# Moving the split-weight buffers and activations of a kernel's tail to other SBUF offsets

## The edit

Each of the three split buffers of the tail is now seen through two sets of tensors: `wh`/`wl` for halves that stream, and `wh_keep`/`wl_keep` for halves whose weights stand, which begin 8 words later. All streamed ones begin at a multiple of 64 words, all standing ones at 8 beyond one. The high and low parts are no longer neighbours: of buffer 0 the high part lies in the old ring space (TAIL) and the low part in the space behind the working areas (HOLE, now 48832). The fourth buffer and the FFN's activations (`actTh`, `actTl`, `sil`, `prod`) move by 40 words, to 32576, also a multiple of 64. `wifp` moves by 40 words. `split_half` picks the set by the kind of unit; all instructions, their shapes, their order and their waits are the same.

```diff
@@ -328,21 +328,31 @@
         m_h = area("m_h", REST + 10496, FF_E)
         g2b = area("g2b", REST + 11008, D)
 
-        HOLE = REST_END - 2 * HALF
-        spl_at = [(TAIL, TAIL + HALF), (TAIL + 2 * HALF, TAIL + 3 * HALF), (HOLE, HOLE + HALF)]
-        wh = [area(f"wh{i}", spl_at[i][0], HALF, dt=F32R) for i in range(SPLITS)]
-        wl = [area(f"wl{i}", spl_at[i][1], HALF, dt=F32R) for i in range(SPLITS)]
-        wh.append(area("wh_extra", REST, HALF, dt=F32R))
-        wl.append(area("wl_extra", REST + HALF, HALF, dt=F32R))
+        PAGE, SKEW = 64, 8
+        EVEN = REST + (TAIL - REST) % PAGE
+        HOLE = TAIL + -(-(REST + 16296 - TAIL) // PAGE) * PAGE
+        NEXT = PAGE + HALF
+        stream_at = [(TAIL, HOLE), (TAIL + NEXT, TAIL + 2 * NEXT), (HOLE + NEXT, HOLE + 3 * HALF)]
+        keep_at = [(h + SKEW, l + SKEW) for h, l in stream_at[:2]] + [(HOLE + SKEW + 2 * HALF, HOLE + SKEW + 3 * HALF)]
+        assert HOLE >= REST + 16296 and HOLE + SKEW + 4 * HALF <= REST_END
+        assert TAIL + 2 * NEXT + SKEW + HALF <= TAIL + 4 * HALF
+
+        def split_areas(name, ats):
+
+            return [[area(f"w{p}_{name}{i}", at[q], HALF, dt=F32R) for i, at in enumerate(ats)]
+                    for q, p in enumerate("hl")]
+
+        wh, wl = split_areas("stream", stream_at + [(EVEN, EVEN + HALF)])
+        wh_keep, wl_keep = split_areas("keep", keep_at)
         hTh = area("hTh", TAIL + 4 * HALF, KD, T, dt=F32R)
         hTl = area("hTl", TAIL + 5 * HALF, KD, T, dt=F32R)
         assert TAIL + 6 * HALF <= TAIL_END
 
-        actTh = area("actTh", REST, NF, T, dt=F32R)
-        actTl = area("actTl", REST + 5632, NF, T, dt=F32R)
-        sil = area("sil", REST + 11264, 2, NB)
-        squares_of = area("squares_of", REST + 11264, NT, D)
-        prod = area("prod", REST + 12288, 2, NB)
+        actTh = area("actTh", EVEN, NF, T, dt=F32R)
+        actTl = area("actTl", EVEN + 5632, NF, T, dt=F32R)
+        sil = area("sil", EVEN + 11264, 2, NB)
+        squares_of = area("squares_of", EVEN + 11264, NT, D)
+        prod = area("prod", EVEN + 12288, 2, NB)
 
         def by_gate(b, tt=None):
 
@@ -362,11 +372,11 @@
         wsT = area("wsT", REST + 12808, SG, P)
         gain_sg = area("gain_sg", REST + 13320, D)
         gain_sb = area("gain_sb", REST + 14344, D)
-        wifp = area("wifp", REST + 13320, KD, 2, P, dt=F32R)
+        wifp = area("wifp", REST + 13360, KD, 2, P, dt=F32R)
         wifh, wifl = wifp[:, :, 0, 0:2 * MH], wifp[:, :, 1, 0:2 * MH]
         small = area("small", REST + 15496, 800)
         mT = small[0:MH, 536:536 + T]
-        assert REST + 15496 + 800 <= HOLE
+        assert EVEN + 13312 <= REST + 13360 and REST + 13360 + 2048 <= REST + 15496
         gT = small[0:2 * MH, 168:168 + T]
         hm = hn
         spatial_stat = small[:, 144:148].rearrange("p (a n) -> p a n", a=NT)
@@ -611,12 +621,16 @@
             return flat[:, i * HALF:(i + 1) * HALF]
 
         def split_half(h, part):
-            unit, flat = units_b[halves[h][0]], part[split_buffer(h)]
+
+            unit, b = units_b[halves[h][0]], split_buffer(h)
+            kept = wh_keep if part is wh else wl_keep
+            if unit[0] == "in" and unit[1:] != (1, 0):
+                return kept[b].rearrange("p (k w n) -> p k w n", k=KD, w=2)
             if unit[0] == "in":
-                return flat.rearrange("p (k w n) -> p k w n", k=KD, w=2)
+                return part[b].rearrange("p (k w n) -> p k w n", k=KD, w=2)
             if unit[0] == "mix" and unit[1] in ("q", "k"):
-                return flat.rearrange("p (k n) -> p k n", k=KD)
-            return flat
+                return kept[b].rearrange("p (k n) -> p k n", k=KD)
+            return part[b]
 
 
         EARLY_QKV, EARLY = 12, 16
```

## The program it belongs to

```python
def swiglu(x, w_in, w_out):
    gate, up = jnp.split(x @ w_in, 2, axis=-1)
    return (jax.nn.silu(gate) * up) @ w_out

def second_block(x, ...):
    x = x + 0.5 * swiglu(rmsnorm(x, ffn1_norm_g), ffn1_w_in, ffn1_w_out)    # 1024 -> 2*2816 -> 1024
    xn = rmsnorm(x, mix_norm_g)
    proj = xn @ w_mix_in            # q, k, v, o, gates, z, gate_m, gate_s
    ...
    x = x + merged @ w_mix_out
    x = x + 0.5 * swiglu(rmsnorm(x, ffn2_norm_g), ffn2_w_in, ffn2_w_out)
    return rmsnorm(x, final_norm_g)
```

## The kernel as it stood

| what | value |
|---|---|
| median of 3 runs | 1249.92 us |
| the profiled execution's own time | 1247.39 us |
| its span | 1245.7 us |
| PE busy, share of the span | 1061.7 us, 85% |
| PEld (weight loads, overlap PE) | 801.2 us, 64% |
| DVE busy | 511.2 us, 41% |
| ACT busy | 402.6 us, 32% |
| chain that ended last | PE 70%, DMA 23%, DVE 3%, ACT 2% |
| of it L2113, L2114, L2115 | 17% each |

### One profiled run, no edit

The page is one execution under the profiler, slowest core; times in us unless marked ns, Lnnn a source line. Parts: engine busy times, 40 slices in busy tenths (PEclk is TensorE's granted clock), DMA queues, the critical chain, the costliest instruction groups (busy, mean ns, idle before and its releaser), DMA issues.

```text
span 1245.7 us, 16272 instructions
## 1 busy us (share of the span) xinstructions
PE 1061.7 (85%) x7140; PEld 801.2 (64%) x7140; DVE 511.2 (41%) x609; ACT 402.6 (32%) x486; POOL 42.0 (3%) x70
## 2 busy tenths in 40 slices
PE   6999999655656473738799999999999999999998
PEld 3996694322212130313299998889888778999986
DVE  3544641210202020202065454466744886555543
ACT  2435732000000000000164444355645435434432
POOL 1001200000000000000010000000000310000000
PEclk9999999887878786969899999999999999999999
DMA  9898899999999999999996555456545346555520
GB/s 365 296 408 324 300 369 392 428 427 427 428 429 427 429 426 428 428 424 420 401 299 196 165 183 203 155 199 212 185 154 177 125 171 220 177 166 198 202 103 34
DMA packets 111521, 358.15 MB, mean 288 GB/s; under 512 B 8388, under 2 KB 56152, under 8 KB 96856
## 3 DMA queue, kind: packets, MB, share of 16 engines
q1 hardware_dynamic: 109816, 353.63, 73.5%
q10 hardware_dynamic: 1632, 3.45, 0.9%
HBM read 356.01 MB, written 1.05 MB: 287 GB/s over the span
## 4 chain that ended last, share of the span: by engine, by line
PE 70%; DMA 23%; DVE 3%; ACT 2%; issue 1%; SPq 1%; POOL 0%; DVEq 0%; ACTq 0%
PE psum L2113 17%; PE psum L2115 17%; PE psum L2114 17%; DMA ring<-in_moe_w_down_dram 7%; DMA spare<-in_moe_w_gate_dram 5%; DMA ring<-in_moe_w_up_dram 5%; PE psum L2401 4%; PE psum L2441 3%; DMA spare<-in_moe_w_down_dram 3%; DMA spare<-in_moe_w_up_dram 2%; DMA ring<-in_ada_w_dram 2%; PE psum L2388 2%; PE psum L2430 1%; PE psum L2347 1%; PE psum L2165 1%; PE psum L2449 1%
## 5 line engine op out<-in xcount | busy, mean ns | idle before, releaser
L1674 DVE TENSOR_TENSOR wl<-ring,wh 128x2048 fp32r<-128x2048 f32 x99 | 227.2, 2302 | 220.9 <-ACT wh L1127 220.7
L1127 ACT ACTIVATE wh<-ring 128x2048 fp32r<-128x2048 f32 x99 | 189.2, 1916 | 282.3 <-PE psum L2115 281.4
L2113 PE MATMUL psum<-hTh,wh 128*128 128x256 f32 x800 | 226.3, 283 | 0.6 <-DVE hTl L1697 0.6
L2114 PE MATMUL psum<-hTl,wh 128*128 128x256 f32 x800 | 225.8, 282 | 0.0
L2115 PE MATMUL psum<-hTh,wl 128*128 128x256 f32 x800 | 225.6, 282 | 0.0
L2113 PEld LDWEIGHTS psum<-hTh,wh 128*128 128x128 f32 x800 | 152.5, 191 | 0.9 <-issue 0.8
L2115 PEld LDWEIGHTS psum<-hTh,wl 128*128 128x128 f32 x800 | 152.5, 191 | 0.0
L2114 PEld LDWEIGHTS psum<-hTl,wh 128*128 128x128 f32 x800 | 152.5, 191 | 0.0
L2401 PE MATMUL psum<-spare,m_xT 128*32 128x512 f32 x416 | 91.3, 676 | 58.5 <-DMA ring<-in_moe_w_up_dram 32.1
L2401 PE MATMUL psum<-ring,m_xT 128*32 128x512 f32 x352 | 98.3, 665 | 14.2 <-DMA ring<-in_moe_w_up_dram 12.3
L1630 DVE TENSOR_TENSOR m_h<-m_sg,psum 128x512 f32<-128x512 f32 x8 | 8.2, 1026 | 206.1 <-PE psum L2401 169.5
(11 more groups left out here) (369 smaller groups left out, 1650.2 us busy)
## 6 DMA issues: line engine op xcount, KB each, us to landing
ring<-in_ffn_w_in_dram SPq DMA_DIRECT2D x44, 1024.0 KB, 7.7
ring<-in_moe_w_down_dram SPq DMA_DIRECT2D x18, 2048.0 KB, 38.3
ring<-in_w_mix_in_dram SPq DMA_DIRECT2D x32, 1024.0 KB, 6.3
spare<-in_moe_w_up_dram SPq DMA_DIRECT2D x14, 2048.0 KB, 34.7
ring<-in_ada_w_dram SPq DMA_DIRECT2D x24, 1024.0 KB, 14.6
ring<-in_moe_w_gate_dram SPq DMA_DIRECT2D x12, 2048.0 KB, 32.2
spare<-in_moe_w_gate_dram SPq DMA_DIRECT2D x12, 2048.0 KB, 39.4
ring<-in_moe_w_up_dram SPq DMA_DIRECT2D x10, 2048.0 KB, 36.1
```

The source lines that it names most:

```text
L1127: a.activation(dst, src, ACT.Copy).then_inc(split_h, 1)
L1674: v.tensor_tensor(split_half(h, wl), raw_half(h), split_half(h, wh).bitcast(FP32), ALU.subtract)\
L2113: t.matmul(dst, sh, mh, start=first, stop=False, skip_group_check=True)
L2114: t.matmul(dst, sh, ml, start=False, stop=False, skip_group_check=True)
```

## Timing with the edit

The edit hardly moved the run time (-0.46%).

The kernel after takes 1242.99 us (median of 20 runs, 1241.73 to 1246.67), the kernel before 1248.36 us (median of 20, 1246.78 to 1253.85). The ratio is 0.9954, 95% interval 0.9944 to 0.9964, so the change saves 5.7 us (4.5 to 7.0); the medians themselves are 5.4 us apart. The profiled execution took 1242.77 us, its span is 1241.0 us.

A forecast was written before the change was run, and what follows sets the result against it. It took the tail to be bound by TensorE's matmuls, with the splitting engines running ahead. Gains of 3, 1.7, 3.7 and 0.2 us sum to 8.6 us, less a little for waits, giving 1241.7 us, range 1237 to 1247.

The forecast's parts named there:

- Its mechanism: In the tail, from 633.8 us on, only addresses move, so time can change only through the interval between matmuls.
- The rival: Tail: the region shared with activations sets the interval; streamed halves in buffers 0 and 1 lose 3 us, 1253 us; slower 0.05.
- The term of the standing weights: Tail, standing weights at offset eight everywhere: of 50 standing halves some 34 gain 0.09 us, 3 us.
- The term of the down projections: Tail, products against actTh: 528 matmuls gain 0.007 us each, 3.7 us, the least sure term.
- The term of the 512-column streams against hTh: Tail, weights streamed against hTh: of 28 halves about 10 gain 24 x 0.007 us, 1.7 us.
- all on the path: Tail: the whole 8.6 us counts as saved time, less a little for waits that are at the edge.
- The term of the second FFN's first unit: First unit of the second input projection in the tail: a gain of perhaps 0.2 us.

The follow-up runs named there:

- The six experiments: Five variants of the kernel after and one of the kernel before, each moving offsets of split buffers or activations; measured between 1245.53 and 1251.12 us.

## Review

### Why the prediction was right, and what was mis-sized

The prediction said 1241.7 us, in a range of 1237 to 1247; measured were 1242.99. Its mechanism, that only the interval from one matmul to the next changes, and that it changes with the offsets of the two operands, is what the runs show. The time was met so closely partly by luck. The forecast counted terms of 8.6 us, less a little for waits, down from 1249.92 us, the median of three runs; over 20 runs the kernel before takes 1248.36 us, and 5.7 us were saved. The same net saving of 8.2 us, taken from 1248.36 us, would have said 1240.2 us. The prediction gave "faster by over 0.5%" a chance of 0.68 and "within 0.5%" 0.27. The measured 0.46% is in the less likely of the two, with an interval, 0.36% to 0.56%, that contains the bound.

**The main cause, as predicted: the distance between the SBUF addresses of TensorE's two operands sets the interval between matmuls.** With both operands at the same offset modulo 64 words a matmul of 256 columns against standing weights is issued every 0.120 us, with 8 words between them every 0.1183 us. For 512 streamed columns it is the other way round: 0.2267 us at distance 0, 0.2333 us at 8 words, and 0.234 us where the activations were 24 words off. The change brings all of the tail's weight products but those of one unit to the faster of these distances. With the offsets swapped and every buffer left in the region that the change gave it, the kernel took 1249.55 us, 1.0004 times the kernel before: nothing of the gain was left. Moving only the activations hTh and hTl of the changed kernel, by 56 words, made the tail 606.0 us long against 599.1 us.

**The rival, that the regions of the buffers set the interval, fell.** It was the prediction's way to a slower kernel. The swapped offsets in unchanged regions refute it from one side: there every interval followed the distance. From the other, the kernel before with only the FFN activations moved by 40 words, its split buffers untouched, was 2.1 us faster, and only the buffers at distance 0 gained.

**The term of the standing weights, forecast 3 us for 34 slow halves, was 2.4 us.** That is the sum of the three standing stages, 1.03 + 0.35 + 0.98 us. A half gained 0.08 us (5.76 to 5.68) and not 0.09, and before, about 9 of every 24 six-matmul intervals were already fast and not 8, as the fast stretch of buffer 2, the one that lay 8 words off, ran on into the next half. With the shift by eight words of the standing weights alone taken back, the kernel took 1246.43 us, 3.4 us more, and its tail was 3.9 us longer: that is more, because it slows all 50 halves, and the change had to gain only what buffer 2 didn't have yet.

**The term of the down projections, forecast 3.7 us and called the least sure, was met best of all: 1.54 + 1.88 = 3.4 us.** Putting actTh and actTl back alone lengthens the tail by 3.6 us. By the trace it is the largest single part of the gain; by the medians that one step back costs 2.1 us (0.9971 / 0.9954 = 1.0017), with intervals of more than a microsecond on either side.

**The term of the 512-column streams against hTh, forecast 1.7 us, gave about 1 us.** (The streamed stages are 0.20 us shorter and 0.80 us longer, and the latter contain the 1.63 us of the clock dip: 0.20 + 0.83. They also contain the unit of the next term.) Of the halves that stream against hTh, 9 had the slow interval before, and not 10. The larger error is "all on the path": the prediction had the splitting engines run ahead of TensorE. In the mixing stages PE already waited for the splits of the next half, 0.6 us in total, and faster matmuls made it wait 0.8 us. With slow streams it waited only 0.2 us. What a matmul gains there is in part given back as a wait for VectorE.

**The term of the second FFN's first unit, forecast 0.2 us of gain, had the wrong sign.** The change moved its weights from 8 and 24 words off to distance 0, as streams should be. The unit took 12.34 us before and 12.40 us after. It streams 256 columns and not 512, and its matmuls come every 0.120 us at distance 0 but every 0.1167 us at 8 words, in the kernel with the offsets swapped. The prediction went by whether the weights stand or stream; the unit goes with the number of columns. It costs little here, as the whole unit takes 12.33 us with the faster interval, waits included.

**Not foreseen: the clock.** In the profiled execution the granted clock fell to 0.50 for eight matmuls of 512 columns at 885.9 us, 1.63 us lost. The sum of the rest is 6.8 us, less this is 5.2 us, what the tail's length shows; how often the dip comes in executions that weren't profiled isn't known. The six experiments and the kernel before didn't show it here, after the same 2.40 us without large matmuls, so it isn't put down to the change. The Trainium skill ("TensorE: Matmul & The Clock Gate", "What's actually happening") has the same two levels of 1.2 and 2.4 GHz; the granted clock here was at these two, 0.50 with an interval of 0.427 us and 1.00 with 0.227 us.

### What to carry to other kernels

When a stage is bound by back-to-back matmuls, compare the intervals (start to start, not durations) between buffers that do the same work. Here a difference of one to three per cent that followed the buffer and not the time was an effect of its address, and a free gain. Choose the distance modulo 64 words separately for each number of columns that stream, by measurement: here it was 8 for 256 columns, whether the weights stood or streamed, and 0 for 512 columns; standing weights with 512 columns weren't measured. Count the gain only where PE doesn't already wait for its feeder, and take the base from many runs when the effect is half a per cent.

### What the runs showed that was not expected

- The sign of the effect turns with the number of columns: 8 words apart is 1.4% faster for 256 columns against standing weights (0.1183 against 0.120 us), 2.8% faster for 256 columns of streamed weights (0.1167 against 0.120 us), and 2.9% slower for 512 streamed columns (0.2333 against 0.2267 us).
- Where PE's two operands lie relative to each other matters at all. The Trainium skill ("SBUF — State Buffer", "Who interferes with whom") gives PE two SBUF read ports, one for the moving operand and one for weight loads, and calls them independent. Here the interval depends on the distance between the two operands, so the measurement and "independent" differ, and the measurement decides. Through what the distance acts is not shown.
- The Trainium skill ("TensorE: Matmul & The Clock Gate", "Back-to-back issue gap") puts an isolated gap at N/2.4 + 2.5 ns, by which an estimate is 109 ns for 256 columns and 216 ns for 512. The best intervals of the change are above both, 118 and 227 ns with these fp32r operands; the same section's sustained 131 ns for 512 columns is not seen in this tail.
- With a buffer 16 words off, matmuls against its standing weights came every 0.1133 us in the first FFN and in q and k, 4% under the best of the change, but every 0.118 us in the first half of all and in the whole second FFN. There may be more to gain than the change took. What decides it was not found.
